# First input and weights loaded in four parts, gates' projection with its 16 columns stationary, in a two-layer decoder trunk

## The diff under test

The load of XT (2 MB) and of the first weight chunk (2 MB) are each issued in four parts by feature slices, in turn (XT part, weight part, ...), each with a semaphore of its own. The first projection comes first in unit 0; its 16 slices wait for the part that they need, in the first of its two column blocks. The waits for the small inputs, the norms and the constants come behind it. The gates' projection of both layer-0 units moves behind projection 0: the 16 columns are stationary and 256 tokens move, so the result lies 16 x 256. ScalarE copies it to SBUF, and behind projection 1 TensorE transposes it in two pieces; the gates' arithmetic on VectorE and ScalarE reads these and moves behind projection 0's work.

```diff
--- before.py
+++ after.py
@@ -16,6 +16,7 @@
 RING = 3
 DIAGS = 3
 GROUP = 8
+PARTS = 4
 HALF_TOPK = 16
 TOPK = 8
 LN_EPS = 1e-5
@@ -70,7 +71,7 @@
     WEIGHTS = {
         "ktok": 0.7, "vtok": 0.7, "bcb": 0.9, "bcg": 0.9, "seg": 0.9, "kq": 0.6, "kk": 0.9, "T0": 0.7, "w": 0.7, "u": 0.7,
         "P": 1.8, "TPU": 1.8, "ws": 0.6, "o": 0.6, "ds": 0.6, "oss": 1.4, "z": 1.0, "later": 2.0, "sbo": 2.0, "score": 0.0,
-        "xT": 0.0, "norm_g": 0.0, "norm_b": 0.0, "ba": 0.0, "gcum": 0.0, "l2": 0.0, "rows": 0.0,
+        "xT": 0.0, "norm_g": 0.0, "norm_b": 0.0, "ba": 0.0, "ba_turned": 0.0, "gcum": 0.0, "l2": 0.0, "rows": 0.0,
     }
 
     def stage(name):
@@ -162,14 +163,16 @@
     for u, (l, f) in enumerate(UNITS):
         FIRST.append(len(PLAN))
         stage("proj")
-        if l % 2 == 0:
-            plan("ba", u)
         for w in range(NFIRST):
             load("proj", u, w)
             plan("proj", u, w, cost=0.0 if w < 2 and u != 2 else 1.0)
             if l % 2 and 1 <= w < 5:
                 plan_vectors(1, u - HALVES, (w - 1,))
             if l % 2 == 0:
+                if w == 0:
+                    plan("ba", u)
+                if w == 1:
+                    plan("ba_turned", u)
                 if w == 3:
                     plan("gcum", u)
                 if 3 <= w < 7:
@@ -447,7 +450,8 @@
         spilled = sem("spilled")
         fill_done = sem("fill_done")
         fill_read = [sem(f"fill_read{b}") for b in range(2)]
-        x_turned_landed = sem("x_turned_landed")
+        x_turned_landed = [sem(f"x_turned_landed{i}") for i in range(PARTS)]
+        first_landed = [sem(f"first_landed{i}") for i in range(PARTS - 1)]
         mem_landed = sem("mem_landed")
         small_landed = sem("small_landed")
         ident_made = sem("ident_made")
@@ -582,9 +586,16 @@
                 was_read(sp, "norm_b", 1, u - HALVES, 3)
                 sp.dma_start(spill[f], X[:, TU * f:TU * f + TU, :]).then_inc(spilled, 16)
 
-            sp.dma_start(XT[:, :], x_turned.rearrange("p k t -> p (k t)")).then_inc(x_turned_landed, 16)
+            first = gdn_chunks[0].rearrange("p k c -> p (k c)")
+            xt = x_turned.rearrange("p k t -> p (k t)")
+            for i in range(PARTS):
+                part = slice(KT * T // PARTS * i, KT * T // PARTS * (i + 1))
+                sp.dma_start(XT[:, part], xt[:, part]).then_inc(x_turned_landed[i], 16)
+                part = slice(KT * WCOLS // PARTS * i, KT * WCOLS // PARTS * (i + 1))
+                sp.dma_start(W[:, 0, part], first[:, part]).then_inc(first_landed[i] if i < PARTS - 1 else w_landed[0], 16)
             for name in LOADS:
-                weights(*name)
+                if LOADS[name]:
+                    weights(*name)
                 if name == ("proj", 0, 0):
                     sp.dma_start(small_sb[:, :], small).then_inc(small_landed, 16)
                     sp.dma_start(NV[:, :], norms_in).then_inc(small_landed, 16)
@@ -739,17 +750,29 @@
                 for j in range(8):
                     was_read(pe, "xT", u, 0, j)
 
+            def first_projection():
+
+                ps = sub(group("proj", 0, 0), 2)
+                w = W[:, 0, :].rearrange("p (k c) -> p k c", c=WCOLS)
+                for b in range(2):
+                    for k in range(KT):
+                        if b == 0 and k % (KT // PARTS) == 0:
+                            i = k // (KT // PARTS)
+                            pe.wait_ge(x_turned_landed[i], 16)
+                            pe.wait_ge(first_landed[i] if i < PARTS - 1 else w_landed[0], 16)
+                        last = pe.matmul(ps[:, b, :], w[:, k, b * P:b * P + P], xT[:, k, :], start=(k == 0), stop=(k == KT - 1))
+                done(last)
+                pe.wait_ge(ident_made, 1)
+                pe.wait_ge(consts_made, 1)
+                pe.wait_ge(small_landed, 16 * 2)
+
             def project(u):
                 l = UNITS[u][0]
-                if l % 2 == 0:
-                    ps = group("ba", u)
-                    for t in range(TU):
-                        for k in range(KT):
-                            last = pe.matmul(ps[:, 16 * t:16 * t + 16], xT[:, k, t * P:t * P + P], wba[:, k, :],
-                                             start=(k == 0), stop=(k == KT - 1))
-                    done(last)
                 for w in range(NFIRST):
-                    by_feature(group("proj", u, w), weights("proj", u, w), xT, KT)
+                    if u == 0 and w == 0:
+                        first_projection()
+                    else:
+                        by_feature(group("proj", u, w), weights("proj", u, w), xT, KT)
                     if l % 2 == 0:
                         beside_projection(u, w)
                     elif 1 <= w < 5:
@@ -787,6 +810,17 @@
 
             def beside_projection(u, w):
                 f = UNITS[u][1]
+                if w == 0:
+                    ps = group("ba", u)
+                    for k in range(KT):
+                        last = pe.matmul(ps[0:16, 0:T], wba[:, k, :], xT[:, k, :], start=(k == 0), stop=(k == KT - 1))
+                    done(last)
+                if w == 1:
+                    ps = group("ba_turned", u)
+                    was_read(pe, "ba", u)
+                    for t in range(TU):
+                        last = pe.transpose(ps[:, 16 * t:16 * t + 16], bgT[:, t * P:t * P + P], ident[0:16, 0:16])
+                    done(last)
                 if w == 3:
                     pe.wait_ge(g_made, u + 1)
                     ps = group("gcum", u)
@@ -1129,10 +1163,6 @@
                     expert_slot(u, k - GROUP - LAG)
 
             experts = Experts(expert_step)
-            pe.wait_ge(ident_made, 1)
-            pe.wait_ge(consts_made, 1)
-            pe.wait_ge(small_landed, 16 * 2)
-            pe.wait_ge(x_turned_landed, 16)
             for u, (l, f) in enumerate(UNITS):
                 project(u)
                 (deltanet if l % 2 == 0 else stick_breaking)(u)
@@ -1244,6 +1274,8 @@
                         if w >= 2:
                             act.wait_ge(conv_made, 8 * f + w - 1)
                         copy_out(convin[:, w % 2, :, 3:3 + T], "proj", u, w, shape=2)
+                        if w == 0:
+                            copy_out(bgT, "ba", u, cols=T, rows=16)
                         if w == 1:
                             gates(u)
                     if w >= 1:
@@ -1272,7 +1304,7 @@
                     act.activation(dst, sub(fill_bank(*name), 2), func).then_inc(fill_read[FILL[name] % 2], 1)
 
             def gates(u):
-                experts.before("ba", u)
+                experts.before("ba_turned", u)
                 act.wait_ge(gate_in, u + 1)
                 link(act.activation(ge[:, :, :], gx[:, :, :], ACT.Exp))
                 act.activation(gl[:, :, :], ge[:, :, 0:H], ACT.Ln, bias=1.0).then_inc(gate_exp, 1)
@@ -1544,8 +1576,9 @@
                     for c in range(4):
                         final_chunk(1, u - HALVES, c)
                     return
-                gates(u)
                 for w in range(8):
+                    if w == 1:
+                        gates(u)
                     if w == 2:
                         decays(u)
                     if 4 <= w:
@@ -1578,10 +1611,10 @@
                                 link(ins)
 
             def gates(u):
-                experts_full(dve, "ba", u)
-                ps = sub(bank("ba", u)[:, 0:32], 2)
+                experts_full(dve, "ba_turned", u)
+                ps = sub(bank("ba_turned", u)[:, 0:32], 2)
                 link(dve.tensor_tensor(ga[:, :, :], ps[:, :, H:2 * H], dtb[:, None, :].to_broadcast([P, TU, H]), ALU.add))
-                read(dve.tensor_scalar(gx[:, :, H:2 * H], ps[:, :, 0:H], -1.0, 80.0, ALU.mult, ALU.min), "ba", u)
+                read(dve.tensor_scalar(gx[:, :, H:2 * H], ps[:, :, 0:H], -1.0, 80.0, ALU.mult, ALU.min), "ba_turned", u)
 
                 link(dve.scalar_tensor_tensor(out=gx[:, :, 0:H], in0=ga[:, :, :], scalar=-1.0, in1=ga[:, :, :],
                                               op0=ALU.mult, op1=ALU.min), gate_in)
```

## What the kernel has to compute

```python
x: (1, 512, 2048) float32; two layers; layer 0 mixes with a gated DeltaNet, layer 1 with stick-breaking attention
p = x @ gdn_w_in[li]
q, k, v, z, b, a, qm = jnp.split(p, gdn_splits, axis=-1)      # b and a: 8 columns each, one of each per head
mix = gated_deltanet(q, k, v, z, b, a, gdn_conv[li], gdn_a_log[li], gdn_dt_bias[li], gdn_onorm[li])
# in it:
qkv = jax.nn.silu(causal_conv(jnp.concatenate([q, k, v], -1), conv_w))
beta = jax.nn.sigmoid(b.astype(f32))
g = -jnp.exp(a_log.astype(f32)) * jax.nn.softplus(a.astype(f32) + dt_bias.astype(f32))
# then, in each layer:
mem_o = memory_attention(qm, mem, mem_w_kv[i])
y = jnp.concatenate([mix, mem_o], axis=-1) @ w_out[i]
x = layer_norm(DN_ALPHA * x + y, ln_mix_g[i], ln_mix_b[i])
f = peer(x, peer_w_q[i], peer_keys[i], peer_u[i], peer_v[i])  # 32 gathered expert rows of u and of v per token
x = layer_norm(DN_ALPHA * x + f, ln_ffn_g[i], ln_ffn_b[i])
```

## Baseline

| what | value |
|---|---|
| median of 3 runs | 2848.7 us (2840.58 to 2849.86) |
| the profiled execution | 2843.82 us, span 2841.7 us |
| granted TensorE clock, mean | 0.912 |
| TensorE busy | 2327.7 us (82%) |
| VectorE busy | 1693.7 us (60%) |
| TensorE busy in 616 to 730 us (projections of unit 1) | 114.00 of 114.00 us, clock 0.98 |
| granted clock in 603 to 616 us | 0.64 |
| DMA | 799.35 MB, mean 281 GB/s |

### One profiled run, no edit

One profiled execution on the slowest core, in us unless ns is written; L12 is line 12 of the kernel. 1 busy time (PEld: TensorE's weight loads), 2 busy tenths in 40 slices (PEclk: granted clock), 3 DMA queues, 4 the chain that ended last, 5 costly groups with the idle time before them and its releaser, 6 DMA issues. The chain is left out here.

```text
span 2841.7 us, 28611 instructions
## 1 busy us (share of the span) xinstructions
PE 2327.7 (82%) x11460; PEld 1914.1 (67%) x11460; DVE 1693.7 (60%) x2442; ACT 579.5 (20%) x1075; POOL 748.9 (26%) x554
## 2 busy tenths in 40 slices
PE   7999999999678879896996578859878887067788
PEld 7888888888566667885885467848766677023233
DVE  1233321274888875665668776756877768675552
ACT  0422221214222221211024111210342121010101
POOL 1000000012423222202335533103444332444441
PEclk9999999999799899998998789979988999589998
DMA  4421215366877768946999989639997896779996
GB/s 185 149 90 70 80 52 192 141 252 248 323 287 298 265 230 353 364 178 251 394 416 372 393 334 412 257 152 390 397 374 293 353 405 252 279 320 422 380 423 229
DMA packets 93747, 799.35 MB, mean 281 GB/s; under 512 B 10352, under 2 KB 10416, under 8 KB 10544
## 3 DMA queue, kind: packets, MB, share of 16 engines
q0 software_dynamic: 73728, 536.90, 47.5%
q1 hardware_dynamic: 19888, 260.62, 23.4%
HBM read 789.09 MB, written 8.39 MB: 281 GB/s over the span
## 5 line engine op out<-in xcount | busy, mean ns | idle before, releaser
L1905 DVE CUSTOM_DVE_ANT_0 UR<-UR,X 128x2048 f32<-128x2048 f32 x256 | 587.2, 2297 | 277.8 <-DMA UR<-in_peer_u,idx 256.4
L658 POOL DMA_INDIRECT VR<-in_peer_v,idx x256 | 370.6, 1448 | 1175.3 <-DVE VR L1929 958.6
L658 POOL DMA_INDIRECT UR<-in_peer_u,idx x256 | 367.0, 1434 | 883.8 <-DVE gate L1895 573.4
L1929 DVE SCALAR_TENSOR_TENSOR VR<-VR,coef 128x2048 f32<-128x2048 f32 x186 | 437.0, 2350 | 130.0 <-DMA VR<-in_peer_v,idx 122.0
L1122 PE MATMUL acc<-VR,diag 128*128 128x512 f32 x512 | 247.2, 634 | 155.0 <-issue 80.3
L704 PE MATMUL banks<-XT,W 128*128 128x256 f32 x1472 | 326.1, 383 | 4.5 <-ACT XT L1203 3.4
L704 PEld LDWEIGHTS banks<-XT,W 128*128 128x128 f32 x1472 | 282.1, 192 | 47.5 <-issue 8.9
L1122 PEld LDWEIGHTS acc<-VR,diag 128*128 128x128 f32 x512 | 99.6, 202 | 297.9 <-issue 244.8
L712 PE MATMUL banks<-W,MIX 128*128 128x256 f32 x1128 | 258.0, 392 | 30.6 <-DMA W<-in_out_chunks 19.5
L777 PE MATMUL acc<-XT,W 128*128 128x256 f32 x1024 | 269.4, 411 | 0.0
L712 PEld LDWEIGHTS banks<-W,MIX 128*128 128x128 f32 x1128 | 221.4, 197 | 66.5 <-issue 34.7
(11 more groups left out here) (330 smaller groups left out, 2787.7 us busy)
## 6 DMA issues: line engine op xcount, KB each, us to landing
W<-in_gdn_chunks SPq DMA_DIRECT2D x28, 2048.0 KB, 8.3
W<-in_sb_chunks SPq DMA_DIRECT2D x28, 2048.0 KB, 11.7
W<-in_out_chunks SPq DMA_DIRECT2D x32, 1536.0 KB, 10.2
W<-in_query_chunks SPq DMA_DIRECT2D x24, 2048.0 KB, 9.2
W<-in_kv_chunks SPq DMA_DIRECT2D x8, 2048.0 KB, 8.1
X<-in_x SPq DMA_DIRECT2D x3, 2048.0 KB, 10.8
UR<-in_peer_u,idx POOLq DMA_INDIRECT x256, 11.1
VR<-in_peer_v,idx POOLq DMA_INDIRECT x256, 9.8
```

Source lines behind the costliest of these rows:

```text
L658: pool.indirect_dma_start(ring[:, n % RING, :], None, rows, bass.IndirectOffsetOnAxis(idx[:, u % 2, t, s:s + 1], 0)).then_inc(landed[n % R ...
L1905: dve.tensor_tensor_reduce(a, a, X[:, TU * UNITS[u][1] + k // SLOTS, :], 1.0, 0.0, ALU.mult, ALU.add, hdot[:, gi, k % GROUP:k % GROUP + 1] ...
L1929: dve.scalar_tensor_tensor(out=a, in0=a, scalar=c, in1=VR[:, m % RING, :], op0=ALU.mult, op1=ALU.add).then_inc(v_freed[m % RING], 1)
```

## A guess before measuring

TensorE was taken as the bound, input loads at the very start. Terms 14.5 - 0.4 + 3.5 gave 17.6 us gained, a little given back to later waits: 2832 us, range 2822 to 2841.

## Timing with the edit

Faster: a run takes 0.72% less time than it did.

| | before | after |
|---|---|---|
| median | 2848.7 us (2840.58 to 2856.57, 7 runs) | 2828.64 us (2824.34 to 2832.46, 7 runs) |
| profiled execution, its span | 2843.82, 2841.7 us | 2831.69, 2829.6 us |
| granted clock, mean | 0.912 | 0.914 |

The ratio is 0.9928, 95% interval 0.9908 to 0.9948: 20 us faster, with 2832 forecast.

The account below looks back on a forecast made before the run.

Parts of the forecast that it names:

- the transposes: Two transposes added with the gates' projection's wide form: forecast to give back 0.4 us.
- The first unit's gain: Unit 0, start of the second projection: 29.1 instead of 43.6 us, 14.5 us gained.
- the two absolute times: Forecast starts of unit 0's second projection: near 43.6 us before the change, 29.1 us after.
- The first projection: Start of unit 0: 3 parts in 8 done under the loads, 40 records left, 8.7 us, ending at 22.2 us.
- The gates' projection: Streams 256 columns 16 times, 32 records at 0.216 us: 6.9 us, against 13.65 us before in unit 0.
- The row that it took as the bound: Two 512-column matmuls start 0.95 us before the next work; so 256 columns need no more than a projection's record.
- The second unit: Unit 1's gates' projection: 10.78 us falls to 6.9 + 0.4, 3.5 us gained, unless VectorE's expert rows take it back.
- The feared way to a slower kernel: First 600 us: unrested TensorE with narrow early matmuls granted 5% less clock, 30 us, for 2861 us; slower 0.03.

## Review

### Why the prediction was right, and where its terms were off

The forecast was 2832 us, 17.6 us gained; measured were 2828.64 us and a ratio of 0.9928, or 20 us. Direction and size hold. The gain has two causes of like size. TensorE starts its work 9.5 us earlier, at 6.6 us instead of 16.1, since it no longer waits for whole loads and the norms. And it loses less to the half clock: some 5.5 us less in unit 0, where it ran at 1.2 GHz until 11.8 us and not until 33.2 us, and the 6.1 us gained in unit 1, where the clock fell in the old narrow form of the gates' projection (16 columns moving) and did not fall in the new wide one (256 tokens moving). With 0.4 us off for the transposes, unit 0 gives 14.7 us at its third projection; with unit 1's 6.1 that is 20.8.

- **The first unit's gain was forecast as 14.5 us at the second projection, less 0.4 us for the transposes.** Measured were 15.15 us (45.33 against 30.18 us) and 14.7 us at the third projection. Each of the two absolute times was too early, by 1.7 and 1.1 us, so the difference was right in part by luck. The 1.7 us are the clock: the sum gave every wide matmul record the 0.216 us of the full clock, and the first 8 of before's first projection took 0.427. The row it used shows it: 15.53 us for 63 records, where 64 at the full clock have 13.98. Of the 1.1 us, 0.7 are the last part, which landed at 14.2 us and not 13.5; TensorE, with 12 records at the half clock, came to it only 0.3 us after that.
- **The first projection was put together from "the loads land near 13.5 us, then 40 records remain", to end at 22.2 us.** It ended at 23.2 us, by another way: TensorE started with the first part at 6.6 us, needed 5.2 us for 12 records at half the clock, and with that never waited for a later part. With the narrow form put back at the new place, a change that this projection does not feel, the clock rose at 9.9 us, and then TensorE did wait, 0.58 us, for the last part; the projection ended at 23.2 us all the same. Loads and slow start were nearly balanced, and the slow start cost about 0.3 us there.
- **The gates' projection was forecast to fall from 13.65 to 6.9 us because it streams 256 columns in 32 records.** 7.0 us was measured, 0.219 us a record, but the reason was incomplete. (The row that it took as the bound, two 512-column matmuls in 0.95 us, is 0.24 us for 256 columns, more than the 0.216 that it read from it.) At the full clock the old narrow form took 0.112 us a record, 7.2 us for its 64: no slower. It took 13.65 us because TensorE was at 1.2 GHz (0.213 us a record). With the narrow form put back behind the first projection, it started at the full clock, lost it 3.8 us later, and took 10.1 us. With the form alone changed, at the old place, the wide stream raised the clock itself after 5.2 us and took 9.55 us. So the form is worth what it does to the clock, but for 0.2 us.
- **The second unit was forecast at 3.5 us and gave 6.1.** This is the term that was mis-sized. 3.8 us came from the gates' projection (10.78 to 7.0), as forecast. The missing 2.6 us lay in the projection behind it, which lost 3.1 (some 0.5 went again at the edges of the new groups): the narrow stream had brought the clock to 0.50 at 606.6 us, and it stayed there until 620.3 us, so that projection took 16.9 us instead of 13.8. The forecast had both signs and used neither: the granted clock of 0.64 in 603 to 616 us, and 58.48 us for four projections, 3.2 more than four times 13.81. With only the form changed the unit gained 6.4 us; with the narrow form put back it gained 1.5.
- **The feared way to a slower kernel, less clock because TensorE rests less, was not seen.** The mean granted clock was 0.914 against 0.912, and the time at half clock in the profiled runs, with the start counted, was 501 against 533 us. Between the start (33.2 us) and 600 us it was 13.7 us in both. It is the narrow stream, not the lack of rest, that the clock fell in, all five times that a kernel ran it at the full clock: in unit 1 of before, in both units with the narrow form at the new place, and in both units with unused matmuls ahead of the start. It did not fall in the wide form in either unit of three kernels.
- **How the parts of the change share the first unit's gain**, read at the third projection: the wide form alone, 6.0 us; the first projection ahead of it as well, with whole loads, 8.5; the loads in four parts as well, 14.7. Parts are worth 6.2 us (5.2 of it work done under the loads, most of the rest the slow start hidden there), the order 2.5. These are single traces: 0.6 of the 6.0 us are norms that landed earlier, and the first slow period lasted 5.2, 3.3 and 5.2 us in the three, which moves some 1 us between the order and the parts. Without parts the kernel took 2836.5 us, without the wide form 2839.2, with the wide form alone 2832.5; the last lies nearer to the full change's 2828.6 than its 9 us less of early gain says, but its interval, 0.9918 to 0.9974, covers 7 to 23 us, so that total doesn't rank the variants. The early traces do.

That the gain stays to the end rests on the medians alone. The two profiled executions are 12.1 us apart, and the lead shrinks from 20.3 us at 719 us to 11.9 at the last matmul, in work that the change does not touch. The profiled execution of before, 2843.8 us, lies 5.6 us under its median of 2849.4 in 22 runs, and that of after 3.1 us over its own, so the medians are 20.8 us apart. That this equals the early lead is a match of two numbers and no proof that the lead stays. What makes single executions differ by some 10 us in the later units was not looked into.

The Trainium skill, "TensorE: Matmul & The Clock Gate", Part 1, says that the default state of TensorE is the throttled one and that activity releases it. By that rule a kernel's first matmuls are slow wherever they stand; the traces agree, with the clock at full from 11.8, 9.9, 17.1 and 20.7 us in the four kernels that start with matmuls of 256 columns, and from 33.2 us in the one where 64 narrow records come first. The same page, Part 1, "Wait — 56ns, not 53.3ns?", gives back-to-back matmuls of 512 columns 426.7 ns cold and 215.7 ns warm, start to start. The traces have 0.427 and 0.216 us for a float32 record of 256 columns.

### What to carry to other kernels

Where a kernel waits for its first loads, split them and give TensorE wide work on the first part: here two loads in four parts gave 6.2 us, 5.2 of them work done under the loads, and the slow first microseconds cost about 0.3 us. Give a projection onto few columns a try with the few columns stationary and the tokens moving. At the full clock the two forms took the same time here (7.2 and 7.0 us), but a stream of 16 moving columns let the clock fall and made the work behind it slow as well (by 3.1 us in unit 1). When a forecast takes a duration from a row, read the granted clock of its own stretch, and at the start of a trace, the spacing of the matmuls.

### What the hardware showed beyond that

- The narrow stream follows the clock too: 0.112 us a record at 2.4 GHz, 0.213 at 1.2 GHz, both for 128x128 float32 weights. Its weight loads were busy without a break (13.65 of 13.65 us in unit 0), and unused matmuls with 128 moving columns had the same two spacings (21 records in 4.5 us at the half clock, 69 in 7.7 at the full), so the 16 columns do not set it. The Trainium skill, "TensorE: Matmul & The Clock Gate", "LDWEIGHTS (loading the stationary operand)", gives a weight load in ns as the number of its columns divided by 1.2, which is 107 ns for 128. The full-clock spacing agrees within 5 ns; at the half clock the measurement is twice that, and it decides.
- The time from the first wide matmul to the full clock differed: 5.2 us in the kernel after, 3.3 with whole loads, 3.0 with the narrow form put back, 5.2 with the form alone. The time from the first narrow matmul to the fall was 3.0 to 3.8 us four times, behind wide work or 128-column transposes, and 0.7 us where a pause of 1.8 us stood before it. That the DMA beside it lets the clock fall is not seen: in the kernel after, wide matmuls ran beside 434 GB/s in 593 to 595 us at a clock of 1.00.
- A granted clock of 1.00 at the start of a profile can be no more than a missing clock record: before, 64 matmuls there had the spacing of 1.2 GHz.
